# Splitting each weight tile in two halves in a two-layer mLSTM and HGRN2 step

## The edit

Each tile is split in two halves of k blocks (eight and eight; six and six where a tile has 12). ScalarE and VectorE do two instructions for a tile and count two; TensorE waits for the first half, does its k blocks, then waits for the second. The two counters' other users are scaled by two: the load of a tile, and the first two tiles of the HGRN output projection, which still wait for whole tiles.

```diff
-            need(sp, lo_done, freed if isinstance(it, int) else sp.snap(freed))
+            need(sp, lo_done, 2 * freed if isinstance(it, int) else sp.snap(2 * freed))
...
+        def half_of(ph, half):
+            return slice(half * ph.k * P // 2, (half + 1) * ph.k * P // 2)
+
         def split_high(act, ph, it, s):
             n = ph.base + it * ph.per + s
             act.wait_ge(raw_landed[s % ph.ring], ph.landed(it, s) * 16)
             need(act, gemm_done, n - 1)
-            act.activation(w_hi[:, s % 2, 0:ph.k * P], raw[:, s % ph.ring, 0:ph.k * P],
-                           ACT.Copy).then_inc(hi_done, 1)
+            for half in range(2):
+                part = half_of(ph, half)
+                act.activation(w_hi[:, s % 2, part], raw[:, s % ph.ring, part], ACT.Copy).then_inc(hi_done, 1)
 
         def split_low(dve, ph, it, s):
             n = ph.base + it * ph.per + s
-            dve.wait_ge(hi_done, n + 1)
-            dve.tensor_tensor(w_lo[:, s % 2, 0:ph.k * P], raw[:, s % ph.ring, 0:ph.k * P],
-                              w_hi[:, s % 2, 0:ph.k * P].bitcast(F32), ALU.subtract).then_inc(lo_done, 1)
+            for half in range(2):
+                part = half_of(ph, half)
+                dve.wait_ge(hi_done, 2 * n + half + 1)
+                dve.tensor_tensor(w_lo[:, s % 2, part], raw[:, s % ph.ring, part],
+                                  w_hi[:, s % 2, part].bitcast(F32), ALU.subtract).then_inc(lo_done, 1)
...
-            pe.wait_ge(lo_done, n + 1)
-            product_steps(pe, ph, s, range(ph.k), hi, lo, before_k).then_inc(gemm_done, 1)
+            for half in range(2):
+                pe.wait_ge(lo_done, 2 * n + half + 1)
+                ks = range(half * ph.k // 2, (half + 1) * ph.k // 2)
+                last = product_steps(pe, ph, s, ks, hi, lo, before_k)
+            last.then_inc(gemm_done, 1)
...
-                pe.wait_ge(lo_done, H_OUT.base + s + 1)
+                pe.wait_ge(lo_done, 2 * (H_OUT.base + s + 1))
```

## What the kernel has to compute

```python
for i in range(DEPTH):                       # DEPTH = 2
    h = rms_norm(x, norm_mix_g[i])
    if i % 2 == 0:
        out, C, n, m = mlstm_mixer(h, ...)   # h @ w_in, 8 heads, @ w_out
    else:
        out, S = hgrn2_mixer(h, ...)         # h @ w_in, 16 heads, @ w_out
    x = x + out
    a, u = split(rms_norm(x, norm_ffn_g[i]) @ w_up[i])
    x = x + (silu(a) * u) @ w_down[i]        # FF_DIM = 5632
y = rms_norm(x, norm_final_g)
```

## The kernel as it stood

| | before |
|---|---|
| median of three runs | 3362.74 us |
| span of the profiled execution | 3362.1 us |
| profiled core's granted TensorE clock, mean | 0.988 |
| TensorE matmul busy (PE) | 3291.8 us, 98% |
| weight load busy (PEld) | 3214.9 us, 96% |
| VectorE busy (DVE) | 1797.2 us, 53% |
| ScalarE busy (ACT) | 1158.1 us, 34% |
| chain that ended last: PE, DVE, ACT | 91%, 3%, 2% |

### Profiler output for the unedited kernel

How to read it: one execution, slowest core, us unless ns; L and a number is a source line. 1 busy time by engine, 2 the same in 40 slices (tenths; PEclk the granted TensorE clock), 3 DMA queues, 4 the chain that set the end, 5 groups by cost and what they waited for, 6 DMA issues and landing times.

```text
span 3362.1 us, 54467 instructions
## 1 busy us (share of the span) xinstructions
PE 3291.8 (98%) x22096; PEld 3214.9 (96%) x22096; DVE 1797.2 (53%) x2527; ACT 1158.1 (34%) x1306; POOL 78.6 (2%) x130
## 2 busy tenths in 40 slices
PE   7999999999999999999999999998999999999998
PEld 6999998999999999999999999988999999999998
DVE  6455454555534553455666666674555445544554
ACT  4233233333223322224444444443433223222233
POOL 2000000000000000000000000000000000000000
PEclk9999999999999999999999999998999999999999
DMA  5445444555555555555544444453555555555544
GB/s 135 140 114 165 126 129 139 138 150 150 150 150 150 149 150 150 146 142 144 145 127 126 126 126 126 126 139 89 150 150 150 150 150 150 149 150 148 149 132 116
DMA packets 856557, 470.10 MB, mean 140 GB/s; under 512 B 10424, under 2 KB 846144, under 8 KB 856480
## 3 DMA queue, kind: packets, MB, share of 16 engines
q1 hardware_dynamic: 846144, 433.22, 47.2%
q0 software_dynamic: 10144, 35.74, 3.4%
q10 hardware_dynamic: 192, 0.06, 0.0%
HBM read 447.46 MB, written 21.53 MB: 139 GB/s over the span
## 4 chain that ended last, share of the span: by engine, by line
PE 91%; DVE 3%; ACT 2%; DVEq 1%; DMA 1%; issue 1%; SPq 0%; ACTq 0%; POOL 0%; POOLq 0%
PE bank L319 28%; PE bank L321 27%; PE bank L320 27%; PE bank L1509 2%; DVE w_lo L309 2%; ACT w_hi L303 1%; PE bank L1390 1%; PE bank L1560 1%; PE bank L1404 1%; DVEq L1234 1%; PE bank L1548 0%; PE bank L1384 0%; DMA out_dram<-arena 0%; DVE arena L1236 0%; DVE arena L1179 0%
## 5 line engine op out<-in xcount | busy, mean ns | idle before, releaser
L319 PE MATMUL bank<-h_hi,w_hi 128*128 128x320 f32 x4608 | 1455.5, 316 | 13.5 <-DVE w_lo L309 12.3
L321 PE MATMUL bank<-h_hi,w_lo 128*128 128x320 f32 x4608 | 1428.5, 310 | 0.0
L320 PE MATMUL bank<-h_lo,w_hi 128*128 128x320 f32 x4608 | 1428.5, 310 | 0.0
L309 DVE TENSOR_TENSOR w_lo<-raw,w_hi 128x2048 fp32r<-128x2048 f32 (+1 forms) x416 | 935.6, 2249 | 494.8 <-ACT w_hi L303 494.8
L303 ACT ACTIVATE w_hi<-raw 128x2048 fp32r<-128x2048 f32 (+1 forms) x416 | 780.0, 1875 | 760.4 <-PE bank L321 756.7
L319 PEld LDWEIGHTS bank<-h_hi,w_hi 128*128 128x128 f32 x4608 | 870.1, 189 | 27.1 <-DVE w_lo L309 16.9
L320 PEld LDWEIGHTS bank<-h_lo,w_hi 128*128 128x128 f32 x4608 | 870.3, 189 | 0.2
L321 PEld LDWEIGHTS bank<-h_hi,w_lo 128*128 128x128 f32 x4608 | 869.4, 189 | 0.0
L319 PE MATMUL bank<-g_hi,w_hi 128*128 128x320 f32 x1920 | 599.8, 312 | 13.0 <-DVE w_lo L309 6.6
L320 PE MATMUL bank<-g_lo,w_hi 128*128 128x320 f32 x1920 | 596.0, 310 | 0.0
L321 PE MATMUL bank<-g_hi,w_lo 128*128 128x320 f32 x1920 | 596.0, 310 | 0.0
(11 more groups left out here) (280 smaller groups left out, 1780.5 us busy)
## 6 DMA issues: line engine op xcount, KB each, us to landing
raw<-in_ffn_w_up_dram SPq DMA_DIRECT2D x176, 1024.0 KB, 5.7
raw<-in_ffn_w_down_dram SPq DMA_DIRECT2D x64, 1024.0 KB, 6.0
raw<-in_hgrn_w_in_dram SPq DMA_DIRECT2D x64, 1024.0 KB, 6.5
raw<-in_mlstm_w_in_dram SPq DMA_DIRECT2D x48, 1024.0 KB, 5.9
raw<-in_ffn_w_down_dram SPq DMA_DIRECT2D x32, 768.0 KB, 5.1
raw<-in_mlstm_w_out_dram SPq DMA_DIRECT2D x16, 1024.0 KB, 6.1
raw<-in_hgrn_w_out_dram SPq DMA_DIRECT2D x16, 1024.0 KB, 6.1
raw<-in_state_mlstm_C_dram POOLq DMA_DIRECT2D x8, 1024.0 KB, 8.8
```

Of the source, the lines that this page charges most:

```text
L309: dve.tensor_tensor(w_lo[:, s % 2, 0:ph.k * P], raw[:, s % ph.ring, 0:ph.k * P], w_hi[:, s % 2, 0:ph.k * P].bitcast(F32), ALU.subtract).th ...
L319: pe.matmul(out, tile_hi, hi[:, k, :], start=(k == 0), stop=False)
L320: pe.matmul(out, tile_hi, lo[:, k, :], start=False, stop=False)
L321: last = pe.matmul(out, tile_lo, hi[:, k, :], start=False, stop=(k == ph.k - 1))
```

## A guess before measuring

TensorE was taken to set the time, with only its waits for the low part to win: 9 us in HGRN heads, about 1.9 and about 3.5 us elsewhere, together 14 us, giving 3349 us, range 3343 to 3358.

## On the chip

The kernel now needs 0.79% less time.

| | before | after |
|---|---|---|
| median of the runs | 3363.0 us | 3336.6 us (3335.5 to 3337.5) |
| ratio | | 0.9921, 95% interval 0.9908 to 0.9935 |
| span of the profiled execution | 3362.1 us | 3334.0 us |
| mean granted TensorE clock of it | 0.988 | 0.990 |
| chain: PE, DVE, ACT | 91%, 3%, 2% | 96%, 1%, 0% |

The profiled execution of after is the fastest of its four, so the two spans differ by 28.1 us. New lines of the program move the old ones: the products of L319 to L321 are now L325 to L327, the splits L308 and L315.

A forecast was written before the change was run, and what follows sets the result against it.

The forecast's parts named there:

- the plain feed-forward stretch: From 690 to 1610 us TensorE is busy 919.27 of 920 us, so a wait already met costs nothing and nothing is won.
- The rival: A wait inside a tile breaks matmul pipelining: 0.10 us on 416 tiles, 42 us less 14, so 3391 us; slower 0.07.
- the size of the standing still: TensorE stands still for the low part 18 times, 18.9 us in all; about 14 us of it should go.
- 14 waits of 0.64 us in the HGRN heads: One wait per HGRN head, between 1610 and 2430 us, should go whole: 9 us.
- the 4.2 us wait in the HGRN output projection: The one long wait between 1610 and 2430 us should lose about 1.9 us.
- the three waits elsewhere: Three waits outside 1610 to 2430 us, 5.7 us together, should lose about 3.5 us.
- the first half of a tile: Ready some 2.3 us after ScalarE starts instead of 4.2; its eight k blocks keep TensorE busy 3.5 us, covering the second half.
- Together 14 us: Whole-kernel gain: 9 us from HGRN heads, about 1.9 from the 4.2 us wait, about 3.5 from three waits elsewhere.

## Looking back

### Why the prediction was half of what was measured

The kernel became 26.4 us faster (3363.0 to 3336.6 us, ratio 0.9921, interval 0.9908 to 0.9935); 14 us were forecast, with 3343 us as the lowest likely time.

**Main cause.** TensorE stands still for the low part of a weight tile (`w_lo`, made by VectorE from ScalarE's `w_hi`) for 4.6 us in all instead of 18.9. Those 14.3 us are over half of the gain. The forecast counted them rightly and put everything else at nothing; the rest is spread over shorter mLSTM heads, half clock behind two of the waits, short delays, and a lucky start of the profiled execution.

**Right: nothing to win in the plain feed-forward stretch, and nothing to lose.** The forecast held that a wait already met is free there. TensorE was busy 919.27 of 920 us and is busy 907.00 of 907 us now, at 0.147 us a matmul in both. The rival, that a wait inside a tile breaks the stream of matmuls and costs 0.10 us a tile, does not occur.

**Right: the size of the standing still.** The forecast had 14 us of it vanish, and 14.3 us did, in the places forecast: 14 waits of 0.64 us in the HGRN heads are gone, the 4.2 us wait in the HGRN output projection lost 1.9 us, and the three waits elsewhere lost 3.4 us where 3.5 were forecast. Time confirms it for the heads: 13 of them won 9.3 us, 0.72 us a head (41.85 to 41.13 us). Why that is 0.08 us more than the wait was not traced.

**Right in size, not in its reason: the first half of a tile.** The heads' gain was put down to TensorE starting on eight k blocks while the others were still split. With TensorE made to wait for the whole tile, the split still in halves, a head took 41.26 us, so 0.59 of the 0.72 us stay. ScalarE and VectorE now work on one tile at the same time, which completes it 0.8 us sooner (3.4 us instead of 4.2), and that is enough there. That kernel took 3345.6 us; the wait for halves is worth the other 9 us, mostly at the starts of stages.

**Wrong: the sum.** "Together 14 us" added up the time in which TensorE stands still for a low part, and put all else at nothing. The two profiled executions differ by 28.1 us. Beside the 14.3 us these terms were missing, by the same products in both profiles:

First, the mLSTM heads, where TensorE hardly waits for weights: 3.9 us in six of them. Before, four heads with a fall of TensorE's clock to half took 61.8 us each and two without took 60.6; after, two took 61.8 and four 60.2. Over eight profiles there are 4 or 5 falls with whole tiles in this stage and 1 to 3 with halves. The number also differs from execution to execution: a kernel that is the same program up to there had one fall where after had three.

Second, half clock behind two waits: 3.2 us. At the first feed-forward tile the 22 matmuls behind the wait took 4.9 us before and 3.3 after. A long wait makes a fall likely there (four of five profiles, none of three with the short wait) but does not decide it: with this whole wait put back, 2.65 us, the clock stayed up. In the HGRN output projection the 25 matmuls behind the wait took 5.5 us before and 3.8 after. Here the link to the wait is not shown: two other kernels with half waits needed 5.3 and 6.4 us, as long as with whole waits. With TensorE made to wait for the whole tile at these two places alone the kernel took 3341.0 us, 4.3 us more than with half waits; in its profile the waits grew by 2.3 us and the HGRN matmuls by 1.5 us.

Third, short delays: 1.9 us. At six tiles near the end of the first down projection, with 12 k blocks, after gained 0.15 us each; single weight loads came late there before, two of them by the profile for want of a low part. And 1.0 us was won at the first tile of the HGRN input projection, where TensorE had stood still for 0.7 us before; the profile names no releaser there.

Fourth, the start: 2.9 us, and this is luck. In the profile after, TensorE's clock rose at 26 us, before at 43.5 us, with the same TensorE instructions in both up to there. Ahead of the first weight tile's product after already led by 2.4 us. A kernel that is the same program up to 660 us was level with before at the second mLSTM head. How much of this the median of 26.4 us holds is not known.

With these, some 26 of the 28.1 us are accounted for.

**Open.** What halves in the mLSTM input projection are worth was not settled. There alone they gave 3360.5 us, 1.7 us less than before with an interval that holds zero (0.9986 to 1.0005). Taken away there alone they cost 6.7 us (3343.3 us), but in the profile only 2.9 us of it lie in six mLSTM heads; 2.3 lie ahead of them, and 2.7 in the HGRN output projection, where nothing was changed and the clock was at half all the same. Why fewer falls of the clock stand in the profiles with halves was not tried.

**The range** was too narrow: it held the uncertainty of the waits, and nothing for the clock, which falls or stays up at several places of this program from one execution to the next, at 1.2 us or more a fall.

### What to carry to other kernels

Where one engine's result feeds a second one's and a third waits for both, two half-size instructions shorten the way to the whole tile by the overlap alone (4.2 to 3.4 us here, for 0.15 to 0.18 us of fixed cost each, an estimate from the two lengths), and an already met wait inside TensorE's stream cost nothing here. When waits of TensorE are taken away, look up the granted clock behind each of them before adding up: behind two waits that shrank by 1.1 and 1.9 us the matmuls took 1.5 and 1.7 us less. Count half clock only where TensorE has work; while it waits, it costs nothing. Before a difference between two profiles is put down to a change, look at a place that the change cannot reach: the start and the HGRN output projection differed here by 2 to 3 us between executions of the same instructions. And forecast such places with a wider range than the waits themselves.

### What the runs showed of the hardware

The clock fell in mLSTM heads in which TensorE was busy 4.00 of 4.00 us during the fall and its list shows no wait for weights just ahead; whether a head has a fall changed from head to head in one execution, and from execution to execution of the same instructions (three falls and one). And the clock's first rise to full came anywhere from 20.8 to 43.5 us in eight profiles. The granted clock has no record of the time ahead of it (its column then reads 1.00), so the half clock there is read from the matmuls. From 16 to 26 us TensorE's instructions of before and after are the same and start within 0.02 us of each other; then the same matmul reads, in before:

```profile
25.96 0.63 PE L1337 MATMUL bank<-h_hi,w_hi 128*128 128x320 f32 x1
```

and in after:

```profile
25.98 0.41 PE L1346 MATMUL bank<-h_hi,w_hi 128*128 128x320 f32 x1
```

0.63 us is also what the first matmul of the first weight tile takes in after at 41.34 us, where the granted clock reads 0.50 (40 to 42 us).

The Trainium skill (TensorE: Matmul & The Clock Gate, section What's actually happening) says that the clock's watch on activity does not start anew with a kernel, so the moment of a rise differs from run to run. The traces agree that it differs; but the page gives 500 ns either way, and here two profiles lie up to 22.7 us apart, so the measurement decides.
